# One 1024-column GpSimd subtraction per weight panel in place of two of 512

## The chip, the cores and the metric

The kernel runs on one core of one Trainium2 chip. The metric is the device time of one execution in microseconds, as the median of several runs. A profile is one execution of the same program, recorded by the hardware. Its engines are PE (TensorE matmul), PEld (TensorE weight load), DVE (VectorE), ACT (ScalarE), POOL (GpSimd) and SP (SyncE, which only issues DMAs here).

## The reference

One layer of a hybrid encoder for 2048 prompt tokens and 32 sample tokens, in float32. Cut to what matters:

```python
proj = x @ w_in                                   # 1024 -> q, k, v and a gated part
attn = window_attention(rotary(q), rotary(k), v)  # window 128, sinks
c = silu(layer_norm(depthwise_conv31(glu(u))))
h = layer_norm(ALPHA * x + concat(attn, c) @ w_out)
up = h @ w_up                                     # 1024 -> 5632
f = (silu(conv3(up)[:D_FF]) * conv3(up)[D_FF:]) @ w_down   # 2816 -> 1024
ple = sigmoid(h @ w_pg + b_pg) * (p @ w_pe)
y = layer_norm(ALPHA * h + f + ple)
```

The outputs are y and the last keys, values and convolution states.

## The kernel before

**Split products.** TensorE multiplies in a shortened float32 format. To keep float32 accuracy, every operand is split in two: `hi` is the value cast to the short format, `lo` is what the cast lost, itself in the short format. Each product is made of three matmuls: `w_hi` by `hi` (L483), `w_hi` by `lo` (L484), `w_lo` by `hi` (L485).

**Weight panels.** The tokens are cut into six tiles of 256, 384, 384, 384, 384 and 290 columns (`LENS`, `WIDTH`; the last tile holds 256 prompt tokens, a gap and the sample). For each tile all 106 weight panels are brought in again, so there are 636 panels (`ORDER`), in one fixed order. A panel is 128 partitions by up to 1024 columns: 540 have 1024, 48 have 768 (the third part of `w_down`) and 48 have 256 (`w_pe`). Panel n passes through four engines:

- SP loads it into `w_raw[n % 3]` (L402), after POOL is done with panel n-3.
- ACT casts it into `w_hi[n % 5]` (L577), after PE is done with panel n-5.
- POOL subtracts: `w_lo = w_raw - w_hi` (L434), after the cast. It does so in two halves of the panel's columns, and only the second tells that the panel is done (`w_lo_done`).
- PE waits for `w_lo_done` and runs the group of up to 24 matmuls (`group`).

After its first memsets POOL has nothing else to do. ACT and DVE have these things between the panels: they take PE's results out of PSUM, apply convolution taps, attention, gates and layer norms. Every engine goes through one list (`PLAN`) in the same order, and each runs its own instructions in order.

**Layer norms.** There are three per tile: `cln` on the convolution, `ln1` and `ln2`. Each needs two sums over blocks of partitions. DVE adds the blocks pairwise in SBUF (`tree`, L1059), and PE then multiplies by a constant matrix (`mean`, L550), which adds over the partitions. That small matmul stands in PE's order between two weight groups. The tree of `ln1` or `ln2` has three additions, each waiting for the one ahead of it:

```python
while nb > 1:
    nb //= 2
    ins = dve.tensor_tensor(sq[:, 0:nb, 0:w], src[:, 0:nb, :], src[:, nb:2 * nb, :], ALU.add)
    src = sq[:, :, 0:w]
    if nb > 1:
        own.step(ins)
        own.wait()
```

For 384 columns these are of 1536, 768 and 384 elements per partition, for 256 columns of 1024, 512 and 256. The steps after the first sum are: `centre` (DVE, L1083), `squares` (ACT, L770), the second tree, `mean` again, `root` (ACT, L775), `scale` (DVE, L1095 and L1098), `affine` (ACT, L783), the cast into `hi` (ACT, L787), and `rest` (DVE, L1103), which makes `lo`. For `ln1` it ends with a copy of two halo columns, `tensor_copy(h_lo, h_keep)` (L1109), which lets PE start the up-projection.

**Other DVE instructions that read two SBUF tensors.** These are `turned * sin` of the rotary part (L901), the statistics and the division of attention (L1034, L1042, L1047), the splits into `lo` (L871, L947, L1053, L1103) and L968. Most of the others (L885, L925, L927, L935, L958, L963, L999) read one tensor of SBUF and one of PSUM.

Of the kernel before, what the change touches and what calls it, by code (L numbers as in the profile page):

```python
# [5 lines left out]
F32 = mybir.dt.float32  # L6
F32R = mybir.dt.float32r
ALU = mybir.AluOpType
# [55 lines left out]
MB, WS, RS, FS, XS = 5, 5, 3, 9, 3  # L64
# [152 lines left out]
def blocks_in(e):  # L217
    return len(PARTS[e[2]]) if e[0] == "d" else PB if e[0] == "pe" else KB
# [23 lines left out]
def build(nc, I, O):  # L242
# [3 lines left out]
    def place(name, cols, dt=F32, offset=None):  # L246
        size = int(np.prod(cols)) * 4
        if offset is None:
            offset = at[0]
            at[0] += -(-size // 32) * 32  # L250
        return nc.alloc_sbuf_tensor_at(name, [P, *cols], dt, offset=offset)
# [13 lines left out]
    w_raw = place("w_raw", [RS, 1024])  # L265
    w_hi = place("w_hi", [WS, 1024], F32R)
    w_lo = place("w_lo", [WS, 1024], F32R)
# [47 lines left out]
    w_hi_done, w_lo_done = sem("w_hi_done"), sem("w_lo_done")  # L315
# [78 lines left out]
    with nc.Block() as block:  # L394

        @block.sync
        def _(sp):
            for n, e in enumerate(ORDER):
                if n >= RS:
                    sp.wait_ge(w_lo_done, n - RS + 1)  # L400
                w = blocks_in(e) * P
                sp.dma_start(w_raw[:, n % RS, 0:w], I["panels"][panel_of(e), :, 0:w]).then_inc(raw_in[n % RS], 16)  # L402
            last = LAST % 2
            sp.wait_ge(qk_done, NT * (1 + HB))
            sp.wait_ge(v_done, NT)
            sp.dma_start(O["kp"], k_ext[:, last, K_CACHE - WINDOW:K_CACHE]).then_inc(rows_out, 16)
            sp.dma_start(O["vp"], v_ext[:, last, K_CACHE - WINDOW:K_CACHE]).then_inc(rows_out, 16)
            sp.dma_start(O["ks"][:, WINDOW - DEC:], k_ext[:, last, K_SMP:K_SMP + DEC]).then_inc(rows_out, 16)
            sp.dma_start(O["vs"][:, WINDOW - DEC:], v_ext[:, last, K_SMP:K_SMP + DEC]).then_inc(rows_out, 16)
            sp.wait_ge(glu_done, NT * HB)  # L410
            sp.wait_ge(state_in, 16)
            sp.dma_start(O["glast"][:, 0], g_in[:, :, G_STATE - HALO:G_STATE]).then_inc(rows_out, 16)
            sp.dma_start(O["glast"][:, 1], g_in[:, :, G_END - HALO:G_END]).then_inc(rows_out, 16)
            sp.wait_ge(kept_done, 2 * FB)
            sp.dma_start(O["ulast"], u_last[:]).then_inc(rows_out, 16)
            sp.wait_ge(rows_out, 7 * 16)
            sp.wait_ge(cache_out, 2 * 16)
            sp.wait_ge(y_out, 16 * (NT + 1))

        @block.gpsimd  # L420
        def _(pool):
            pool.memset(zero[:], 0.0)
            pool.memset(h_keep[:], 0.0).then_inc(zero_set, 1)
            pool.memset(k_ext[:, 0, 0:CHUNK], 0.0)
            pool.memset(v_ext[:, 0, 0:CHUNK], 0.0)
            pool.memset(g_in[:, :, 0:HALO], 0.0)
            pool.memset(mean8[:], 1.0 / D_MODEL)
            pool.memset(mean4[:], 1.0 / CONV_W)
            pool.memset(eps[:], EPS).then_inc(const_set, 1)
            for n, e in enumerate(ORDER):  # L430
                w = blocks_in(e) * P
                pool.wait_ge(w_hi_done, n + 1)
                for c in (slice(0, w // 2), slice(w // 2, w)):
                    ins = pool.tensor_tensor(w_lo[:, n % WS, c], w_raw[:, n % RS, c], w_hi[:, n % WS, c].bitcast(F32),  # L434
                                             ALU.subtract)
                ins.then_inc(w_lo_done, 1)

        @block.tensor
        def _(pe):
# [129 lines left out]
        def _(act):  # L569
# [51 lines left out]
            def take_in(e):  # L621
                _, t, k = e
                w = WIDTH[t]
                if k < IN_K and k % 2 == 0:
                    n = t * HB + k // 2
                    computed(act, e)
                    if n >= 2:
                        act.wait_ge(glu_done, n - 1)
                    act.activation(gate[:, n % 2, 0:w], ps[:, bank(e), 0:w], ACT.Sigmoid).then_inc(gate_done, 1)
                elif k == IN_V:  # L630
                    if t:
                        before = LENS[t - 1]
                        act.wait_ge(qk_done, (t - 1) * (1 + HB) + 1)
                        act.wait_ge(v_done, t)
                        act.copy(k_ext[:, t % 2, 0:CHUNK], k_ext[:, 1 - t % 2, before:before + CHUNK])
                        act.copy(v_ext[:, t % 2, 0:CHUNK], v_ext[:, 1 - t % 2, before:before + CHUNK])
                    computed(act, e)
                    for tok, c, cnt in prompt_and_sample(t, CHUNK, K_SMP):
                        ins = act.copy(v_ext[:, t % 2, c:c + cnt], ps[:, bank(e), tok:tok + cnt])
                    ins.then_inc(v_done, 1)  # L640
# [16 lines left out]
            def first_tap(e):  # L657
                _, t, b = e
                w = WIDTH[t]
                half, j = b % 2, b // 2  # L660
                blk = PARAMS["ffn_w"] + 4 * b
                src, n = ps[:, bank(e), :], t * FB + j
                computed(act, e)
                if t == LAST:
                    act.copy(u_last[:, 0, b, :], src[:, GAP:GAP + FHALO])
                    act.copy(u_last[:, 1, b, :], src[:, w:w + FHALO]).then_inc(kept_done, 1)
                    steps.step(act.copy(src[:, FHALO + GAP:FHALO + SMP], u_state[:, b, :]))
                    steps.wait()
                if n >= 2:
                    act.wait_ge(f_lo_done if half else prod_done, n - 1)  # L670
                elif t == 0:
                    act.wait_ge(qk_done, 2 * (1 + HB))
                if j == 0 and 0 < t < LAST:
                    act.wait_ge(qk_done, (t + 2) * (1 + HB))
                act.activation(u_out[:, n % 2, half, 0:w], src[:, 0:w], ACT.Identity, bias=par[:, blk + 3:blk + 4],  # L675
                               scale=par[:, blk:blk + 1]).then_inc(tap0_done, 1)
# [36 lines left out]
            def ple_gate(e):  # L713
                _, t, m = e
                n = t * KB + m
                computed(act, e)
                if n >= 2:
                    act.wait_ge(ple_done, n - 1)
                act.activation(gate[:, n % 2, 0:WIDTH[t]], ps[:, bank(e), 0:WIDTH[t]], ACT.Sigmoid, bias=prm("b_pg", m)
                               ).then_inc(sig_done, 1)  # L720
# [532 lines left out]
```

## Time and profile before

| | |
|---|---|
| median of 3 runs | 2532.82 us (2529.42 to 2537.08) |
| profiled execution | 2529.42 us, its span 2527.6 us |
| PE busy | 2374.0 us (94%) |
| POOL busy | 1599.9 us (63%), 1284 instructions |
| DVE busy | 1470.6 us (58%) |
| ACT busy | 1276.4 us (50%) |
| mean granted TensorE clock | 0.970 |

The span runs from the first to the last instruction of the profiled execution. Busy times of PE are unions of overlapping matmuls. A duration in the profile can include time in which an instruction has started by the record but waits inside: the same form of an instruction then shows several durations.

### The profile page before, as it was taken

To read this page: it belongs to the slowest core of one execution; us is meant where nothing else is said; L and a number is where in the kernel's file an instruction comes from. 1 tells how busy PE (TensorE), PEld (TensorE's weight loads), DVE (VectorE), ACT (ScalarE), POOL (GpSimd) and SP (SyncE) were. 2 spreads that over 40 slices of the span, in tenths; PEclk is the share of its full clock that TensorE was granted. 3 is DMA by queue.
4 is the path that set the end of the run, shared out by engine and by line. 5 is a ranking of instruction groups with operands and counts; after the bars stand their busy time and mean duration, and the time that the engine had idled before them with its cause. 6 is when DMAs were issued, how large, how long until landed. Compare 5 with 4: busy or idle time off the path is not lost.

```text
span 2527.6 us, 38650 instructions
## 1 busy us (share of the span) xinstructions
PE 2374.0 (94%) x15013; PEld 2335.3 (92%) x15013; DVE 1470.6 (58%) x2366; ACT 1276.4 (50%) x2060; POOL 1599.9 (63%) x1284
## 2 busy tenths in 40 slices
PE   7578999899999999999999999999999999979995
PEld 7478999899999989999998999999999999979995
DVE  5835886366676447666644666663566665354433
ACT  4336656455553535645353564445465445456653
POOL 8246787765566667556566655656675665757873
PEclk9789999999999999999999999999999999989998
DMA  6133454544333454333344433334443333525442
GB/s 231 67 102 112 154 176 147 182 129 138 116 120 123 132 166 142 115 117 126 124 143 149 150 114 115 121 119 155 144 159 117 117 126 111 172 96 181 162 148 88
DMA packets 119046, 341.54 MB, mean 135 GB/s; under 512 B 15312, under 2 KB 43600, under 8 KB 118864
## 3 DMA queue, kind: packets, MB, share of 16 engines
q1 hardware_dynamic: 93360, 308.70, 37.2%
q10 hardware_dynamic: 25504, 30.37, 3.7%
q8 instruction: 120, 1.97, 0.3%
q14 instruction: 62, 0.51, 0.1%
HBM read 330.12 MB, written 8.99 MB: 134 GB/s over the span
## 4 chain that ended last, share of the span: by engine, by line
PE 83%; DVE 8%; ACT 4%; issue 2%; POOL 2%; DMA 1%; ACTq 0%; DVEq 0%
PE ps L483 27%; PE ps L485 26%; PE ps L484 26%; DVE sq L1059 2%; POOL w_lo L434 2%; DVE res L999 1%; PE ps L550 1%; PE ps L522 1%; ACT w_hi L577 1%; DMA w_raw<-in_panels 1%; DVE acc L999 1%; PE ps L531 1%; PE ps L541 1%; ACT sq L770 1%; DVE a_lo L871 1%
## 5 line engine op out<-in xcount | busy, mean ns | idle before, releaser
L434 POOL TENSOR_TENSOR w_lo<-w_raw,w_hi 128x512 fp32r<-128x512 f32 (+1 forms) x1272 | 1598.9, 1283 | 891.5 <-ACT w_hi L577 890.2
L577 ACT CAST w_hi<-w_raw 128x1024 fp32r<-128x1024 f32 (+1 forms) x636 | 622.8, 982 | 586.3 <-PE ps L485 447.4
L483 PE MATMUL ps<-h_hi,w_hi 128*128 128x386 f32 (+5 forms) x2496 | 819.4, 328 | 19.5 <-issue 15.9
L484 PE MATMUL ps<-h_lo,w_hi 128*128 128x386 f32 (+5 forms) x2496 | 810.0, 325 | 0.0
L485 PE MATMUL ps<-h_hi,w_lo 128*128 128x386 f32 (+5 forms) x2496 | 809.7, 324 | 0.0
L483 PEld LDWEIGHTS ps<-h_hi,w_hi 128*128 128x128 f32 x2496 | 476.3, 191 | 27.8 <-issue 22.7
L484 PEld LDWEIGHTS ps<-h_lo,w_hi 128*128 128x128 f32 x2496 | 477.0, 191 | 1.8 <-issue 0.6
L485 PEld LDWEIGHTS ps<-h_hi,w_lo 128*128 128x128 f32 x2496 | 476.9, 191 | 0.0
L483 PE MATMUL ps<-f_hi,w_hi 128*128 128x384 f32 (+2 forms) x1264 | 414.8, 328 | 5.5 <-POOL w_lo L434 2.8
L484 PE MATMUL ps<-f_lo,w_hi 128*128 128x384 f32 (+2 forms) x1264 | 408.0, 323 | 0.0
L485 PE MATMUL ps<-f_hi,w_lo 128*128 128x384 f32 (+2 forms) x1264 | 407.7, 323 | 0.0
L675 ACT ACTIVATE u_out<-ps,par 128x384 f32<-128x384 f32 (+2 forms) x264 | 169.9, 643 | 316.0 <-PE ps L485 314.4
L483 PE MATMUL ps<-a_hi,w_hi 128*128 128x384 f32 (+2 forms) x944 | 304.5, 323 | 22.5 <-DVE a_lo L871 12.5
L925 DVE SCALAR_TENSOR_TENSOR u_out<-ps,par,u_out 128x384 f32<-128x384 f32 (+2 forms) x264 | 152.0, 576 | 271.9 <-ACT u_out L675 271.4
L999 DVE SCALAR_TENSOR_TENSOR acc<-ps,par,acc 128x384 f32<-128x384 f32 (+1 forms) x580 | 307.1, 595 | 0.0
L484 PE MATMUL ps<-a_lo,w_hi 128*128 128x384 f32 (+2 forms) x944 | 301.6, 320 | 0.0
L485 PE MATMUL ps<-a_hi,w_lo 128*128 128x384 f32 (+2 forms) x944 | 301.5, 319 | 0.0
L483 PEld LDWEIGHTS ps<-f_hi,w_hi 128*128 128x128 f32 x1264 | 241.2, 191 | 11.3 <-issue 6.0
L484 PEld LDWEIGHTS ps<-f_lo,w_hi 128*128 128x128 f32 x1264 | 241.3, 191 | 1.9 <-issue 1.2
L485 PEld LDWEIGHTS ps<-f_hi,w_lo 128*128 128x128 f32 x1264 | 240.9, 191 | 0.0
L483 PEld LDWEIGHTS ps<-a_hi,w_hi 128*128 128x128 f32 x944 | 180.7, 191 | 24.4 <-issue 21.7
L484 PEld LDWEIGHTS ps<-a_lo,w_hi 128*128 128x128 f32 x944 | 180.6, 191 | 1.0 <-issue 0.3
(118 smaller groups left out, 2001.4 us busy)
## 6 DMA issues: line engine op xcount, KB each, us to landing
w_raw<-in_panels SPq DMA_DIRECT2D x540, 512.0 KB, 3.3
w_raw<-in_panels SPq DMA_DIRECT2D x48, 384.0 KB, 3.0
w_raw<-in_panels SPq DMA_DIRECT2D x48, 128.0 KB, 2.3
xres<-in_xT ACTq DMA_DIRECT2D x32, 192.0 KB, 3.0
out_yT<-res ACTq DMA_DIRECT2D x4, 1536.0 KB, 5.7
a_raw<-in_xT ACTq DMA_DIRECT2D x6, 768.0 KB, 6.6
out_yT<-res ACTq DMA_DIRECT2D x2, 1024.0 KB, 5.0
x_raw<-in_xT ACTq DMA_DIRECT2D x1, 1536.0 KB, 10.2
```

What stands on the lines that cost most here:

```text
L434: ins = pool.tensor_tensor(w_lo[:, n % WS, c], w_raw[:, n % RS, c], w_hi[:, n % WS, c].bitcast(F32), ALU.subtract)
L483: pe.matmul(out, w_hi[:, sl, c], hi, start=k == 0, stop=False)
L484: pe.matmul(out, w_hi[:, sl, c], lo, start=False, stop=False)
L485: mm = pe.matmul(out, w_lo[:, sl, c], hi, start=False, stop=end)
L522: mm = pe.matmul(ps[CHUNK * ab:CHUNK * ab + CHUNK, AUX + kv, h * P + none:(h + 1) * P], q[r, t % 2, h, c:c + CHUNK], k_ext[r, t % 2, c + n ...
L531: mm = pe.transpose(ps[0:keys, AUX + h // HB, h % HB * P:h % HB * P + rows], prob[0:rows, h, 0:keys], ident[0:rows, 0:rows])
L541: mm = pe.matmul(ps[HD * kv:HD * kv + HD, AUX, ab * HB * CHUNK:ab * HB * CHUNK + HB * n], v_tok[0:keys, 2 * u + ab, HD * kv:HD * kv + HD], ...
L577: act.copy(w_hi[:, n % WS, 0:w], w_raw[:, n % RS, 0:w]).then_inc(w_hi_done, 1)
L675: act.activation(u_out[:, n % 2, half, 0:w], src[:, 0:w], ACT.Identity, bias=par[:, blk + 3:blk + 4], scale=par[:, blk:blk + 1]).then_inc( ...
L925: own.step(dve.scalar_tensor_tensor(dst, src[:, 1:1 + w], par[:, blk + 1:blk + 2], dst, ALU.mult, ALU.add))
L999: ins = dve.scalar_tensor_tensor(dst, src, cw, dst, ALU.mult, ALU.add)
L1059: ins = dve.tensor_tensor(sq[:, 0:nb, 0:w], src[:, 0:nb, :], src[:, nb:2 * nb, :], ALU.add)
```

## The change

POOL's subtraction of a panel is issued once, over all of the panel's columns, in place of twice over half of them. The values are the same, and `w_lo_done` is raised once per panel as before. POOL's 1272 subtractions become 636: 540 of 1024 columns, 48 of 768 and 48 of 256. Nothing else in the program is touched.

```diff
             for n, e in enumerate(ORDER):
                 w = blocks_in(e) * P
                 pool.wait_ge(w_hi_done, n + 1)
-                for c in (slice(0, w // 2), slice(w // 2, w)):
-                    ins = pool.tensor_tensor(w_lo[:, n % WS, c], w_raw[:, n % RS, c], w_hi[:, n % WS, c].bitcast(F32),
-                                             ALU.subtract)
-                ins.then_inc(w_lo_done, 1)
+                pool.tensor_tensor(w_lo[:, n % WS, 0:w], w_raw[:, n % RS, 0:w], w_hi[:, n % WS, 0:w].bitcast(F32),
+                                   ALU.subtract).then_inc(w_lo_done, 1)
```

## Rows read from the trace of the kernel before

**Rows 1.** The page: busy time of each engine, and the chain by line.

```profile
PE 2374.0 (94%) x15013; PEld 2335.3 (92%) x15013; DVE 1470.6 (58%) x2366; ACT 1276.4 (50%) x2060; POOL 1599.9 (63%) x1284
...
PE ps L483 27%; PE ps L485 26%; PE ps L484 26%; DVE sq L1059 2%; POOL w_lo L434 2%; DVE res L999 1%; PE ps L550 1%; PE ps L522 1%; ACT w_hi L577 1%; DMA w_raw<-in_panels 1%; DVE acc L999 1%; PE ps L531 1%; PE ps L541 1%; ACT sq L770 1%; DVE a_lo L871 1%
```

**Rows 2.** Who waited for whom: us in total, times, longest.

```profile
PE ps L550 <- DVE sq L1059: 66.3, 13, 14.8
...
PE ps L483 <- POOL w_lo L434: 7.9, 5, 3.0
```

**Rows 3.** POOL's groups by form (busy, mean ns of one), and seven in a row.

```profile
L434 POOL TENSOR_TENSOR w_lo<-w_raw,w_hi 128x512 fp32r<-128x512 f32 x1080 | 1451.6, 1369 | 790.5 <-ACT w_hi L577 789.4
...
L434 POOL TENSOR_TENSOR w_lo<-w_raw,w_hi 128x128 fp32r<-128x128 f32 x96 | 43.3, 472 | 50.0 <-ACT w_hi L577 49.8
...
13.40 8.80 POOL L434 TENSOR_TENSOR w_lo<-w_raw,w_hi 128x512 fp32r<-128x512 f32 x7
```

**Rows 4.** Timeline at 498 to 507 us: start, duration, engine, line, operation.

```profile
498.98 1.75 DVE L871 TENSOR_TENSOR a_lo<-a_raw,a_hi 128x1536 fp32r<-128x1536 f32 x1
...
498.55 2.93 ACT L577 CAST w_hi<-w_raw 128x1024 fp32r<-128x1024 f32 x3
...
499.66 2.20 POOL L434 TENSOR_TENSOR w_lo<-w_raw,w_hi 128x512 fp32r<-128x512 f32 x1 [3.79 <-ACT w_hi L577]
...
501.82 2.78 POOL L434 TENSOR_TENSOR w_lo<-w_raw,w_hi 128x512 fp32r<-128x512 f32 x1
...
504.56 1.97 POOL L434 TENSOR_TENSOR w_lo<-w_raw,w_hi 128x512 fp32r<-128x512 f32 x1
...
501.31 2.17 DVE L1059 TENSOR_TENSOR sq<-sq 128x1536 f32<-128x1536 f32 x1
...
503.51 1.90 DVE L1059 TENSOR_TENSOR sq<-sq 128x768 f32<-128x768 f32 x1
...
505.44 1.50 DVE L1059 TENSOR_TENSOR sq<-sq 128x384 f32<-128x384 f32 x1
```

**Rows 5.** Timeline at 808 us: a tree's last addition while POOL does nothing.

```profile
807.71 0.56 DVE L1059 TENSOR_TENSOR sq<-sq 128x384 f32<-128x384 f32 x1
```

**Rows 6.** Timeline at 484 to 486 us, POOL with halves of 384 columns.

```profile
484.39 1.73 POOL L434 TENSOR_TENSOR w_lo<-w_raw,w_hi 128x384 fp32r<-128x384 f32 x1
...
485.28 1.26 DVE L1059 TENSOR_TENSOR sq<-sq 128x384 f32<-128x384 f32 x1
```

**Rows 7.** Windows of PE idle ahead of L550: engines' busy time, clock; three of nine, sum.

```profile
496.82:507.00 10.18, 0.00 (x1) 0.00 (x1) 9.63 (x8) 5.94 (x6) 7.34 (x4) 0.68 0.30 95
...
1846.36:1848.47 2.11, 0.00 (x2) 0.00 (x1) 2.08 (x3) 0.92 (x1) 2.11 (x2) 1.00 0.00 0
...
2272.19:2275.52 3.33, 0.00 (x1) 0.00 (x1) 3.29 (x3) 1.93 (x5) 3.33 (x3) 0.97 0.37 125
...
sum 37.14, PE 0.02 PEld 0.01 DVE 36.19 ACT 20.19 POOL 33.96; mean PE 0.00 PEld 0.00 DVE 4.02 ACT 2.24 POOL 3.77
```

**Rows 8.** Timeline at 187 to 191 us: a tree with one panel at POOL.

```profile
187.52 3.33 POOL L434 TENSOR_TENSOR w_lo<-w_raw,w_hi 128x512 fp32r<-128x512 f32 x2 [1.30 <-ACT w_hi L577]
192.00 1.29 POOL L434 TENSOR_TENSOR w_lo<-w_raw,w_hi 128x512 fp32r<-128x512 f32 x1 [1.15 <-ACT w_hi L577]
...
186.81 4.32 DVE L1059 TENSOR_TENSOR sq<-sq 128x1024 f32<-128x1024 f32 x3
```

**Rows 9.** Timeline around the halo copy, at 209 and 2237 us.

```profile
209.92 1.12 DVE L1109 CAST h_lo<-h_keep 128x16 fp32r<-128x16 f32 x1
...
208.59 2.42 POOL L434 TENSOR_TENSOR w_lo<-w_raw,w_hi 128x512 fp32r<-128x512 f32 x1 [4.28 <-ACT w_hi L577]
...
2237.36 0.58 PE L483 MATMUL ps<-h_hi,w_hi 128*128 128x292 f32 x1 [9.17 <-issue]
```

**Rows 10.** Timeline at 59 us, DVE's rotary product.

```profile
58.77 1.55 DVE L901 TENSOR_TENSOR turned<-turned,sin 128x256 f32<-128x256 f32 x1
```

**Rows 11.** A window after PE's wait at 936 us, columns as in rows 7.

```profile
941.20:944.10 2.90, 2.90 (x7) 2.30 (x8) 0.38 (x1) 0.56 (x1) 2.90 (x3) 0.50 0.33 85
```

## The prediction

> **What bounds the kernel now.** I read the page first: PE is busy for 94% of the span, and 79% of the chain that ended last are its three matmul lines [rows 1]. So only what makes PE wait can change the time much. The page also shows POOL busy for 63%: it is not the bound of the kernel, and on the chain it has 2%, some 43 us of 2527.6 [rows 1]. The list of waits says for whom PE waits. It waited 7.9 us for POOL's panels, and 66.3 us for DVE's additions of L1059, in 13 waits [rows 2]. Subtractions of POOL are thus hardly waited for; additions of DVE are. Next I put DVE and POOL side by side in the timeline, where PE waits for such a tree.
>
> The reader is to see a handing over in rows 4. POOL's first half begins at 499.66 by the record and ends at 501.86, 2.20 us later, where seven halves in a row take 8.80 us, 1.26 each [rows 3]. It has waited inside: DVE's L871 ran until 500.73, and POOL ended 1.13 us after that. DVE's first addition (501.31) ends at 503.48. POOL's next half, begun by the record at 501.82, ends at 504.60, again 1.12 after DVE's end. DVE's second addition ends at 505.41, 0.81 after POOL's; POOL's third half ends at 506.53, 1.12 after that, and DVE's third addition at 506.94 [rows 4]. The third lasts 1.50 us here, and 0.56 when POOL does nothing [rows 5]. So a DVE addition with two SBUF inputs and a POOL subtraction never run at once. Each waits until the other's instruction has ended. As DVE's next addition needs the semaphore of the one before, POOL gets in between each time. With halves of 384 columns the third addition lasts 1.26, so it waited 0.70 instead of 0.94 [rows 5, 6]: the wait grows with the length of POOL's instruction.
>
> **What the change does, step by step.**
>
> 1. *POOL's own time.* A half of 512 columns takes 1.257 us in a row (8.80 / 7), one of 128 takes 0.451 (43.3 / 96) [rows 3]. That is 2.10 ns a column and 0.18 us fixed. One of 1024 is not in the trace. The line gives 0.18 + 2.15 = 2.33 us, against 2.51 for two halves. Its lower bound is 2.15 (no fixed part), its upper one the two halves' 2.51, or more if long instructions are worse than the line. I take 2.33: the save is 0.18 us a panel, 0.11 ms in all, nearly all of it off the path. On the chain POOL has 43 us [rows 1], at most 34 halves or 17 panels: 17 x 0.18 = 3.1 us. Part of those 43 us are waits for DVE, so I take **-2 us** (0 to -3.1).
>
> 2. *The trees PE waits for.* Where DVE waits for POOL's half, it will wait for a panel: 2.33 - 1.257 = 1.07 us more a wait, if another panel has been cast by the time of the next one. There are nine trees for whose last addition PE waits and in which DVE waits for POOL. In them PE does nothing for 37.14 us, DVE works for 36.19 and POOL for 33.96 [rows 7]. In four trees (at 497, 936, 1371 and 1807 us) three panels lie ready. In rows 4 their casts take 2.93 us from 498.55 on, so the last is ready at 501.48. Before, DVE waited there for three halves, one and a half panels; after, it waits for three panels: 3 x 1.07 = 3.2 us each, 12.8 in all. In the trees at 1846 and 2216 us DVE waits twice, a second panel is cast before the second addition ends, and the first addition meets no POOL: 2 x 1.07 = 2.1 each, 4.3 in all. The tree at 2252 is one of these, but its first addition now waits for the end of a panel's second half, which comes 0.18 earlier: 2.0. At 2272 the first addition waits for the first half of the second of two panels in a row, so it gets 1.07 less 2 x 0.18 = 0.7 more, then twice 1.07: 2.9. At 190 only one panel is there: POOL's two halves lie between the three additions, and the next begins at 192.00, after 1.15 us without work [rows 8]. One wait of a panel takes the place of two of a half: about 0.1. Sum: 12.8 + 4.3 + 2.0 + 2.9 + 0.1 = **22.1 us**. PE has nothing else in these stretches, as its order holds it at L550, so all of it lies on the path. What is late next is everything behind: weight groups, then casts that wait for PE. They move together, so later stalls keep their length. The last two trees (2500 us on) and those at 129 to 134 us meet no POOL and keep their time.
>
> 3. *Trees with slack.* 23 of the 36 trees end before PE comes to them. There the same waits grow by 0 to 2.1 us. Most end over 2 us ahead, a few less than 1. I take **+1 us** (0 to +8).
>
> 4. *The halo copy.* L1109 copies two columns in 1.12 us because POOL's half got in behind L1103 (208.59 + 2.42 = 211.01, the copy ends at 211.04) [rows 9]. PE waits for it at 211 and at 2237 us, the second time after 9.17 us of nothing [rows 9]. POOL's instruction begins there as the first of its panel, so 1.07 twice: **+2.1 us** (0 to 2.1). In the four tiles between, PE has groups of the next tile's input projection to run.
>
> 5. *The first 70 us.* DVE's rotary products wait too: L901 at 58.77 takes 1.55 us [rows 10], about 1 us of it waiting, and DVE is what PE waits for at 61 to 69 us. Three such waits; where POOL is in the first half of a panel the wait grows by 1.07, in the second half it shrinks by 0.18. **+1.5 us** (-0.5 to +3.2). The waits of attention around 230 to 300 us meet mostly second halves: 0.
>
> 6. *The clock.* After PE's wait at 936 us the granted clock is 0.50 for the 2.9 us from 941.2 on [rows 11]: it costs half of them. The long waits have this already. Where a wait of 2 or 3 us grows by 2 (2216, 2252), a like stretch can be new: 1.45 us each. I take **+1.5 us** (0 to +8).
>
> 7. *SP and PE.* SP loads a slot when POOL is done with a panel. Whoever waited for the second half now waits for the whole, 0.18 earlier or some 1 to 3 us later in the trees, where PE stands anyway. **0 us**.
>
> Sum: -2 + 22.1 + 1 + 2.1 + 1.5 + 1.5 = **+26 us**. The profiled execution took 2529.42 us with a span of 2527.6 (1.8 us around it), so it would become 2555.6. The median shown is 3.4 us higher, 2532.8, so my number is **2559 us**, 1.0% slower.
>
> The Trainium skill has a rule for this, in "SBUF — State Buffer", section "Who interferes with whom": a DVE instruction with two SBUF inputs contends with a GpSimd one that reads SBUF, and whoever starts first holds the shared pair for its whole instruction while the other fully blocks. For 384 and 512 columns the trace agrees (0.70 and 0.94 us of waiting). For 1024 no row shows it; by the rule step 2 is 22.1 us, and were the pair given up half way, step 2 would be about 0.
>
> **The rivals.**
>
> *Nothing to see (same).* The handing over comes at some fixed number of columns and not at the instruction's end, or the trees seldom have a second panel waiting. For it: at 190 us the price is 0.1. Then it is 9 x 0.1 - 2 = -1 us: 2531.7. Against it: the wait follows POOL's length in both forms [rows 5, 6], and in the four long stalls the casts lie ready [rows 4].
>
> *More than the sum (slower still).* The terms of steps 3 and 6 reach their ends: trees with slack hold PE too, and the low clock follows more waits. 22.1 + 8 + 2.1 + 3.2 + 8 - 0 = +43 us: 2576. For it: 23 trees with slack in a kernel where PE is never free. Against it: most trees with slack end over 2 us ahead, and the longest stall has its share of low clock already (0.68 on the mean) [rows 7].
>
> *POOL's pace decides (faster).* If panels are late for PE, each gives 0.18 us. It decides from 7.6 / 0.18 = 42 panels more on the path than DVE loses, and at most 17 are there [rows 1]. With DVE's waits unchanged the time would be 2532.8 - 3.1 = 2529.7; only if all 636 counted would it be 114 us less. PE's waits for POOL are 7.9 us in all [rows 2], which speaks against it. A gain past 0.3% would need a fixed part much larger than the line gives, say 2525 us.
>
> *A long subtraction is worse than two (slower).* Were one of 1024 to take 2.8 us instead of 2.33, each wait would grow by 1.5 and POOL would lose some 5 us on the path: 22.1 x 1.5 / 1.07 + 5 + 5 = +41: 2574. Nothing in the forms of 128 and 512 says so.
>
> **How the numbers follow.** Forecast (2545 to 2570) 0.66; slower still 0.12; a long subtraction is worse 0.05; same 0.12; faster 0.05. About 0.3%, 7.6 us, is what a measurement of this kernel can tell from no change. The likeliest gives 2559. From 2540 up to 2580 lie the forecast, most of "slower still", and cases in which only the four long stalls grow (12.8 - 2 = +11, 2544). Outside are same and faster (0.17) and a rest above. Slower 0.83, same 0.12, faster 0.05.
>
> **What would show it.** Step 1: POOL has 636 subtractions, 2.3 to 2.35 us each when nothing holds them, and its busy time apart from waits falls by 0.11 ms. Step 2: the second and third additions of the nine trees last about 3.0 and 2.6 us instead of 1.9 and 1.5, and PE's waits ahead of L550 rise from 66.3 us to about 88. At 190 us the second lasts longer, and the third 0.42. Step 4: L1109 takes 2.2 us. Step 6: more stretches at clock 0.50. It would be wrong if DVE's additions keep their lengths, if the stalls grow but shrink elsewhere by as much, or if PE waits for w_lo in new places.

## The result, and the profile after

The kernel with one subtraction per panel takes **2574.07 us** (median of 4 runs, 2570.93 to 2574.41), the kernel before 2534.24 us (4 runs, 2529.42 to 2537.08). The ratio is 1.0156, with a 95% interval of 1.0138 to 1.0175: it is 39.8 us slower. The profiled execution took 2572.75 us with a span of 2570.9 us, 43.3 more than that of before, whose profiled execution was the fastest of its four. The changed lines are fewer, so L1059 is now L1057, L550 is L548, L483 to L485 are L481 to L483, L434 is L433, L1109 is L1107, L1047 is L1045 and L901 is L899.

The page, as in [rows 1]: busy time of each engine, and the chain by line.

```profile
PE 2384.2 (93%) x15013; PEld 2344.2 (91%) x15013; DVE 1530.2 (60%) x2366; ACT 1276.0 (50%) x2060; POOL 1490.0 (58%) x648
...
PE ps L481 27%; PE ps L483 26%; PE ps L482 26%; DVE sq L1057 4%; PE ps L548 1%; DVE res L997 1%; POOL w_lo L433 1%; PE ps L520 1%; ACT w_hi L575 1%; PE ps L529 1%; PE ps L539 1%; DMA w_raw<-in_panels 1%; ACT h_raw L781 1%; DVE a_lo L869 1%; ACT sq L768 0%
```

POOL is busy for 109.9 us less and has a smaller share of the chain (1.0% after 1.7%, which the page rounds to 1% and 2%). DVE, of which nothing was changed, is busy for 59.6 us more, with as many instructions: the additions have gone from 2.2% of the chain to 3.5%. PE is busy for 10.2 us more for the same 15013 matmuls, and stands for 33.1 us more.

Who waited for whom, as in [rows 2]:

```profile
PE ps L548 <- DVE sq L1057: 91.5, 15, 14.8
...
PE ps L481 <- POOL w_lo L433: 23.4, 5, 10.2
PE ps L529 <- DVE prob L1045: 19.1, 5, 9.4
...
PE ps L520 <- DVE ps L1135: 12.3, 1, 12.3
```

The wait for the additions is 25.2 us longer than in [rows 2]. The second row looks as if PE now waited for panels (23.4 instead of 7.9), but 18.1 of it are two waits for the halo copy, shown below. In them the panel's semaphore came last by the record; in the kernel before the same two stood as "issue" [rows 9]. Without them PE waits 5.3 us for panels, less than the 7.9 of before. The same care is needed wherever this row is read below.

POOL's groups by form, as in [rows 3]:

```profile
L433 POOL TENSOR_TENSOR w_lo<-w_raw,w_hi 128x1024 fp32r<-128x1024 f32 x540 | 1357.2, 2520 | 925.2 <-ACT w_hi L575 924.8
L433 POOL TENSOR_TENSOR w_lo<-w_raw,w_hi 128x768 fp32r<-128x768 f32 x48 | 96.6, 2018 | 60.5 <-ACT w_hi L575 60.5
L433 POOL TENSOR_TENSOR w_lo<-w_raw,w_hi 128x256 fp32r<-128x256 f32 x48 | 36.3, 757 | 57.0 <-ACT w_hi L575 57.0
```

The timeline of the tree of [rows 4], now from 513 us on (start, duration):

```profile
513.45 3.27 POOL L433 TENSOR_TENSOR w_lo<-w_raw,w_hi 128x1024 fp32r<-128x1024 f32 x1 [3.93 <-ACT w_hi L575]
...
515.10 3.25 DVE L1057 TENSOR_TENSOR sq<-sq 128x1536 f32<-128x1536 f32 x1
...
516.69 3.85 POOL L433 TENSOR_TENSOR w_lo<-w_raw,w_hi 128x1024 fp32r<-128x1024 f32 x1
...
518.38 2.98 DVE L1057 TENSOR_TENSOR sq<-sq 128x768 f32<-128x768 f32 x1
...
520.51 3.05 POOL L433 TENSOR_TENSOR w_lo<-w_raw,w_hi 128x1024 fp32r<-128x1024 f32 x1
521.39 2.58 DVE L1057 TENSOR_TENSOR sq<-sq 128x384 f32<-128x384 f32 x1
```

It is the pattern of [rows 4] with longer teeth. The three additions lasted 2.17, 1.90 and 1.50 us there; here 3.25, 2.98 and 2.58, each 1.08 more. The ends alternate: POOL's first panel at 516.72, DVE's first addition at 518.35, POOL's second at 520.54, DVE's second at 521.36, POOL's third at 523.56, DVE's third at 523.97.

Windows of PE idle ahead of L548, the nine of [rows 7]: first, second, last, and the sum.

```profile
511.94:524.02 12.08, 0.01 (x1) 0.00 (x0) 12.01 (x8) 4.61 (x5) 10.10 (x3) 0.64 0.30 102
953.22:962.02 8.80, 0.00 (x1) 0.01 (x1) 8.73 (x5) 2.33 (x2) 8.32 (x3) 0.64 0.37 119
...
194.69:195.56 0.87, 0.00 (x1) 0.00 (x1) 0.78 (x2) 0.84 (x2) 0.00 (x0) 1.00 0.08 28
sum 59.91, PE 0.04 PEld 0.04 DVE 59.37 ACT 19.65 POOL 53.81; mean PE 0.00 PEld 0.00 DVE 6.60 ACT 2.18 POOL 5.98
```

The sum was 37.14 [rows 7], so it grew by 22.8 us. The tree with one panel ready, as in [rows 8]:

```profile
191.75 2.75 POOL L433 TENSOR_TENSOR w_lo<-w_raw,w_hi 128x1024 fp32r<-128x1024 f32 x1 [1.44 <-ACT w_hi L575]
...
192.28 2.76 DVE L1057 TENSOR_TENSOR sq<-sq 128x512 f32<-128x512 f32 x1
...
195.08 0.42 DVE L1057 TENSOR_TENSOR sq<-sq 128x256 f32<-128x256 f32 x1
```

One long wait takes the place of two, and the third addition is free. The halo copy (all six), and PE behind the last of them, as in [rows 9]:

```profile
L1107 DVE CAST h_lo<-h_keep x6: 2195/2263/2266, 214.3 to 2272.1; 128x16 fp32r<-128x16 f32 x6
...
2274.38 0.58 PE L481 MATMUL ps<-h_hi,w_hi 128*128 128x292 f32 x1 [10.24 <-POOL w_lo L433]
```

Other products of two SBUF tensors, and PE behind them. The first is the product of [rows 10]; then that small addition (now L1040) and the division of attention, the last f_lo ahead of an up-projection, and a tree that had slack before:

```profile
57.26 2.12 DVE L899 TENSOR_TENSOR turned<-turned,sin 128x256 f32<-128x256 f32 x1
...
72.92 0.69 PE L520 MATMUL ps<-k_ext,q 64*64 64x64 f32 x5 [12.32 <-DVE ps L1135]
...
243.81 1.11 DVE L1040 TENSOR_TENSOR sden<-ssum,sesk 128x8 f32<-128x8 f32 x1
...
245.19 3.17 DVE L1045 TENSOR_TENSOR prob<-prob,sinv 128x1024 f32<-128x1024 f32 x1
...
248.41 0.44 PE L529 MATMUL ps<-ident,prob 128*128 128x128 f32 x2 [3.83 <-DVE prob L1045]
...
344.17 0.36 PE L481 MATMUL ps<-h_hi,w_hi 128*128 128x258 f32 x1 [1.87 <-DVE f_lo L938]
...
406.37 0.59 PE L548 MATMUL ps<-sq,mean 128*128 128x384 f32 x1 [1.76 <-DVE sq L1057]
```

In the kernel before, PE waited 8.39 us at the first of these places, 1.86 at the division, 0.28 at the f_lo, and did not stop at the tree. Ahead of the division stands a small addition with two SBUF inputs (L1042), 0.16 us long:

```profile
69.44 0.48 PE L522 MATMUL ps<-k_ext,q 64*64 64x64 f32 x3 [8.39 <-DVE ps L1137]
...
238.84 0.16 DVE L1042 TENSOR_TENSOR sden<-ssum,sesk 128x8 f32<-128x8 f32 x1
...
239.27 2.01 DVE L1047 TENSOR_TENSOR prob<-prob,sinv 128x1024 f32<-128x1024 f32 x1
...
241.34 0.33 PE L531 MATMUL ps<-ident,prob 128*128 128x128 f32 x1 [1.86 <-DVE prob L1047]
```

The granted clock has two levels here, 1.0 (2.4 GHz) and 0.50 (1.2 GHz). It stands at 0.50 behind the stall at 953 us, as in [rows 11], where the stretch was 2.90 us long:

```profile
962.03:965.90 3.87, 3.87 (x10) 3.26 (x11) 0.40 (x1) 0.56 (x1) 0.00 (x0) 0.50 0.42 135
```

Where the 43.3 us between the two profiled spans are, from PE's idle stretches in both traces:

| place | before | after | difference | forecast |
|---|---|---|---|---|
| nine trees with a stall | 37.14 | 59.91 | +22.8 | +22.1 |
| halo copy, 209 and 2264 us | 15.92 | 18.07 | +2.2 | +2.1 |
| rotary part, 61 us | 8.39 | 12.32 | +3.9 | +1.5 |
| division of attention, 244 to 311 us | 3.72 | 8.30 | +4.6 | 0 |
| f_lo at 342 us | 0.28 | 1.87 | +1.6 | none |
| trees with slack, 405 and 502 us | 0 | 2.45 | +2.4 | +1 |
| late panels, without the halo waits | 7.9 | 5.3 | -2.6 | -2 |
| what is left (-1.5 of it at 356 us) | | | -1.7 | none |
| PE idle, all | 153.6 | 186.7 | +33.1 | |
| PE busy (clock) | 2374.0 | 2384.2 | +10.2 | +1.5 |

The row of the rotary part varies from trace to trace, as the experiments below show. The stall there is 8.4 to 9.9 us in the five traces whose first 22 panels are halves (before, whole_near, whole_tile0, hold_halves, swap_hold; 9.3 on the mean), and 11.4 to 12.5 in the four with whole ones (after, whole_far, whole_head, hold_whole; 12.0 on the mean). So +2.7 is a better figure for that row than the +3.9 of this pair.

### The profile page after: what moved, and what is told of

The parts are those of the page before. It is cut to its first block, busy times and chain, and to the rows that moved or that the text cites. A ratio compares the mean times of both kernels' runs of the same rounds, so it can differ in the third digit from the quotient of the medians.

```text
span 2570.9 us, 38014 instructions
## 1 busy us (share of the span) xinstructions
PE 2384.2 (93%) x15013; PEld 2344.2 (91%) x15013; DVE 1530.2 (60%) x2366; ACT 1276.0 (50%) x2060; POOL 1490.0 (58%) x648
## 3 DMA queue, kind: packets, MB, share of 16 engines
q8 instruction: 120, 1.97, 0.3%
## 4 chain that ended last, share of the span: by engine, by line
PE 83%; DVE 10%; ACT 4%; issue 1%; POOL 1%; DMA 1%; ACTq 0%; DVEq 0%
PE ps L481 27%; PE ps L483 26%; PE ps L482 26%; DVE sq L1057 4%; PE ps L548 1%; DVE res L997 1%; POOL w_lo L433 1%; PE ps L520 1%; ACT w_hi L575 1%; PE ps L529 1%; PE ps L539 1%; DMA w_raw<-in_panels 1%; ACT h_raw L781 1%; DVE a_lo L869 1%; ACT sq L768 0%
## 5 line engine op out<-in xcount | busy, mean ns | idle before, releaser
L433 POOL TENSOR_TENSOR w_lo<-w_raw,w_hi 128x1024 fp32r<-128x1024 f32 (+1 forms) x636 | 1489.0, 2349 | 1042.7 <-ACT w_hi L575 1042.3
L481 PE MATMUL ps<-h_hi,w_hi 128*128 128x386 f32 (+5 forms) x2496 | 821.5, 329 | 22.8 <-POOL w_lo L433 20.9
L483 PE MATMUL ps<-h_hi,w_lo 128*128 128x386 f32 (+5 forms) x2496 | 811.9, 325 | 0.0
L481 PEld LDWEIGHTS ps<-h_hi,w_hi 128*128 128x128 f32 x2496 | 478.5, 192 | 31.0 <-POOL w_lo L433 22.1
L483 PEld LDWEIGHTS ps<-h_hi,w_lo 128*128 128x128 f32 x2496 | 479.0, 192 | 0.0
L481 PE MATMUL ps<-f_hi,w_hi 128*128 128x384 f32 (+2 forms) x1264 | 415.8, 329 | 2.5 <-POOL w_lo L433 1.7
L483 PE MATMUL ps<-f_hi,w_lo 128*128 128x384 f32 (+2 forms) x1264 | 408.4, 323 | 0.0
L481 PE MATMUL ps<-a_hi,w_hi 128*128 128x384 f32 (+2 forms) x944 | 305.0, 323 | 21.4 <-DVE a_lo L869 12.4
L483 PE MATMUL ps<-a_hi,w_lo 128*128 128x384 f32 (+2 forms) x944 | 302.0, 320 | 0.0
L481 PEld LDWEIGHTS ps<-f_hi,w_hi 128*128 128x128 f32 x1264 | 242.0, 191 | 8.1 <-issue 4.9
L483 PEld LDWEIGHTS ps<-f_hi,w_lo 128*128 128x128 f32 x1264 | 241.4, 191 | 0.0
L481 PEld LDWEIGHTS ps<-a_hi,w_hi 128*128 128x128 f32 x944 | 181.2, 192 | 23.3 <-issue 21.6
## 6 DMA issues: line engine op xcount, KB each, us to landing
x_raw<-in_xT ACTq DMA_DIRECT2D x1, 1536.0 KB, 11.4
```

The lines of the kernel that those rows point to most:

```text
L433: pool.tensor_tensor(w_lo[:, n % WS, 0:w], w_raw[:, n % RS, 0:w], w_hi[:, n % WS, 0:w].bitcast(F32), ALU.subtract).then_inc(w_lo_done, 1)
L481: pe.matmul(out, w_hi[:, sl, c], hi, start=k == 0, stop=False)
L483: mm = pe.matmul(out, w_lo[:, sl, c], hi, start=False, stop=end)
```

## The experiments

Eleven kernels were run. In the diffs `parts` is the number of equal parts of a panel that POOL's loop goes over: 2 in the kernel before, 1 in the changed one. Each time is compared with runs of the kernel before on the same chip (medians 2532.81 to 2534.24 us).

| kernel | ratio to before [95%] | us from before |
|---|---|---|
| the change | 1.0156 [1.0138, 1.0175] | +39.8 |
| whole_near | 1.0092 [1.0079, 1.0105] | +23.5 |
| whole_far | 1.0067 [1.0054, 1.0080] | +16.2 |
| whole_head | 1.0012 [1.0003, 1.0021] | +2.3 |
| whole_tile0 | 1.0040 [1.0027, 1.0052] | +9.5 |
| quarters | 0.9996 [0.9984, 1.0009] | -0.6 |
| hold_whole | 0.9974 [0.9963, 0.9985] | -7.4 |
| hold_halves | 0.9923 [0.9910, 0.9937] | -19.8 |
| swap_hold | 0.9910 [0.9896, 0.9923] | -22.9 |
| halves_drained | 1.0013 [1.0004, 1.0022] | +3.8 |
| quarters_drained | 1.0126 [1.0111, 1.0142] | +33.1 |
| all_three | 1.0103 [1.0089, 1.0117] | +26.8 |

**Where the loss is made: whole panels near the nine trees alone, and everywhere else alone.** The nine trees meet the panels around 36, 129, 235, 341, 447, 456, 552, 559 and 562; four panels around each are in `NEAR`, 35 in all, as one panel (561) stands near two of them.

```diff
+NEAR = {h + d for h in (36, 129, 235, 341, 447, 456, 552, 559, 562) for d in range(-1, 3)}
-parts = 2
+parts = 1 if n in NEAR else 2       # whole_near
+parts = 2 if n in NEAR else 1       # whole_far
```

> The kernel before, but with one whole subtraction for the 36 panels that POOL handles around the nine stalls of the layer norm trees (panel numbers 35 to 38, 128 to 131, 234 to 237, 340 to 343, 446 to 449, 455 to 458, 551 to 554, 558 to 564), halves elsewhere. Theory A (a DVE addition waits until POOL's instruction has ended, and a whole one holds it 1.07 us longer at each handing over): the nine stalls grow from 37.1 to about 60 us as in the changed kernel, and low clock behind them costs some 5 to 8 us more, so 26 to 32 us slower than before, over half of the change's 40 us in 6% of the panels. Theory B (PE gets w_lo later because a whole subtraction delays it): the loss is spread over all panels in proportion, about 2 us here. Theory C (every DVE instruction is slowed a little by longer POOL instructions, wherever it is): likewise about 2 to 5 us here.

> The complement: halves for the 36 panels around the nine stalls, one whole subtraction for all others. Theory A: the nine stalls stay at 37 us; what is left of the change is the first 70 us (+4), the attention of the first tile (+5), the halo copy (+2), small new stalls (+3) and their clock, so 10 to 16 us slower than before. Theories B and C: nearly the whole 40 us.

whole_near: 2556.27 us, 23.5 more than before, a little under the 26 to 32 expected. The nine stalls sum to 60.9 us (59.9 in the changed kernel). PE's waits for additions, and for panels:

```profile
PE ps L553 <- DVE sq L1062: 90.0, 13, 14.8
...
PE ps L486 <- POOL w_lo L437: 6.2, 4, 3.0
```

whole_far: 2549.01 us, 16.2 more, and here the waits for additions are near those of before. Of the 25.8 us of waits for panels 18.1 are again the two halo waits:

```profile
PE ps L553 <- DVE sq L1062: 69.6, 15, 14.7
...
PE ps L486 <- POOL w_lo L437: 25.8, 7, 10.2
```

What follows: 35 panels of 636 carry 23.5 of the 39.8 us, and the other 601 carry 16.2. The two sum to 39.7. Each is known to some 3 us, and within that they don't act on each other. The nine trees are the largest term, and there is a second one of two thirds of its size.

**The second term cut up.** whole_head has whole panels for the first 22 panels alone (the first 70 us), whole_tile0 for panels 22 to 114 without those near the first tree.

```diff
-parts = 2
+parts = 1 if n < 22 else 2                          # whole_head
+parts = 1 if 22 <= n < 115 and n not in NEAR else 2 # whole_tile0
```

> Whole subtractions for the first 22 panels alone (the first 75 us), halves elsewhere. Theory A: DVE's rotary products (L901) wait for a whole panel; PE's wait for DVE at 61 us grows from 8.4 to about 12 us, and the kernel is 3 to 5 us slower than before. If instead the first 75 us are set by weights or loads, it is within 1 us of before or faster.

> Whole subtractions for panels 22 to 114 without 35 to 38 (about 80 to 445 us: attention, up-projection and down-projection of the first tile), halves elsewhere. Theory A: both waits of PE for the division of attention grow by 2 us, one new of 0.6, the halo copy 1.1, new stalls at 342 and 404 us 3.5, and low clock behind them 2 to 4 us: 10 to 14 us slower than before. A rival, that the rest of the change is spread over all six tiles: 2 to 3 us.

whole_head: 2536.12 us, +2.3 where 3 to 5 were expected, and PE's stall at 62 us lasts 11.66 us instead of 8.39. whole_tile0: 2543.35 us, +9.5 where 10 to 14 were expected, with PE's stalls of 3.82, 3.83 and 0.64 us behind the division of attention and 7.84 us behind the halo copy, as in the changed kernel (3.83, 3.83, 0.64, 7.83), and 1.82 and 1.76 us where f_lo and the tree at 405 us are late. So of the 16.2 us, some 2.3 come from the rotary part, 9.5 from the first tile's other products and 4.4 from all the rest, of which the halo copy at 2264 us is 1.07 and the clock behind it some more.

**The mechanism taken away: POOL held off the nine trees.** With whole panels, POOL waits ahead of the panel that would meet the tree until DVE has ended it. No work is left out, and the subtractions come later.

```diff
+if n in HOLD:      # the panels named above; the tree of that tile
+    pool.wait_ge(sum_done or sqsum_done, number of that layer norm + 1)
+parts = 1          # hold_whole; 2 in hold_halves
```

> The changed kernel (one whole subtraction per panel everywhere), and POOL in addition waits with nine panels (36, 129, 235, 341, 447, 456, 552, 559, 562) until the tree of additions that PE waits for is finished. The output is the same. Theory A: in the nine trees no DVE addition waits for POOL; the stalls of PE go from 59.9 us to about 18, and with less low clock the kernel is some 42 to 50 us faster than the changed one, 2524 to 2534 us, about equal to the kernel before or a little faster. Theory B (POOL late is what hurts): POOL starts nine panels 3 us later, so it becomes slower than the changed kernel by up to 25 us. Theory C: no change against the changed kernel.

> The kernel before (halves everywhere), with POOL waiting with the nine panels 36, 129, 235, 341, 447, 456, 552, 559, 562 until the tree that PE waits for is finished. Theory A (DVE's additions wait out POOL's instruction): DVE's waits in the nine trees, about 19 us with halves, go away as with whole panels, so the nine stalls end at about 20 us in both, and the kernel takes 2510 to 2516 us, 17 to 23 less than before. Against the run with whole panels and the same waits (2525) it is 10 to 16 us faster, the same as whole panels cost outside the nine trees (16). Theory B (the wait of POOL helps by itself, for instance by moving loads): the gain over the kernel before would be as large as with whole panels over the changed kernel, 49 us.

hold_whole: 2525.37 us, faster than before with POOL's long instruction everywhere. The stalls, with the windows' last columns as in [rows 7]; the sum is of six, as the other three are down to 0, 0.26 and 0.10 us:

```profile
510.62:516.99 6.37, 0.01 (x1) 0.00 (x0) 6.30 (x8) 4.44 (x5) 0.00 (x0) 0.73 0.01 5
945.50:949.02 3.52, 0.00 (x1) 0.00 (x0) 3.45 (x5) 2.33 (x2) 0.00 (x0) 1.00 0.00 0
...
sum 20.52, PE 0.02 PEld 0.01 DVE 20.14 ACT 15.78 POOL 0.00; mean PE 0.00 PEld 0.00 DVE 3.36 ACT 2.63 POOL 0.00
```

POOL is busy for 0.00 us in them. The three additions at 513 us, one row in the timeline, and POOL behind them:

```profile
513.60 3.34 DVE L1067 TENSOR_TENSOR sq<-sq 128x1536 f32<-128x1536 f32 x3
...
517.08 4.70 POOL L442 TENSOR_TENSOR w_lo<-w_raw,w_hi 128x1024 fp32r<-128x1024 f32 x2 [9.30 <-DVE sq L1067]
```

They take 3.34 us with their semaphores between them, against 8.87 in the changed kernel (515.10 to 523.97). POOL's panels that meet no DVE last 4.70 / 2 = 2.35 us: the number that step 1 needed. The 9.30 us are POOL's idle time ahead of its panel, against 3.93 in the changed kernel, so the hold adds some 5 us of it. That costs PE nothing: its waits for panels are 25.3 us here and 25.8 in whole_far, which has no hold, with 18.1 us of halo waits in both. The nine stalls went from 59.9 to 20.9 us, 39.0 less, and the profiled span from 2570.9 to 2522.5, 48.4 less. PE's idle time fell by 37.4 us in all, and its busy time by 11.0 (to 2373.2 us), as less of it stands at clock 0.50 (mean granted clock 0.973 after 0.962).

hold_halves: 2514.07 us against 2533.85, with 24.5 us in the nine stalls, where about 20 were expected. With the trees out of the way, whole panels still cost 11.3 us against halves (2525.37 and 2514.07), which is the second term again, a part of it.

**Shorter pieces: quarters.**

```diff
-parts = 2
+parts = 4
```

> Every panel in four subtractions of a quarter of its columns. Theory A: each handing over costs 0.54 us less than with halves, so the nine stalls shrink from 37.1 us by about 10 to 12, the halo copy by 1; POOL's fixed time grows by 2 x 0.18 us a panel (2.87 us a panel), which is some 6 us where POOL is on the chain, more in the first tile, where a group of PE takes 2.8 us. Net -10 to +10 us against the kernel before, but PE's waits for L1059 fall clearly and those for w_lo rise. Theory B and C: shorter instructions only help, by 10 us and more, with no rise of waits for w_lo.

2532.25 us: no gain. The nine stalls fell from 37.1 to 32.0 us, which is the way the mechanism has it but half of the 10 to 12 us expected, and new stalls came, of 6.52 us at 328 us and 3.59 at 395. PE ahead of the up-projection, and what the chain shows ahead of it:

```profile
334.51 0.55 PE L484 MATMUL ps<-h_hi,w_hi 128*128 128x258 f32 x1 [6.52 <-DVE f_lo L941]
```

```profile
322.25 8.77 DVE a_lo L1054
```

```profile
314.75 14.65 POOL L435 TENSOR_TENSOR w_lo<-w_raw,w_hi 128x256 fp32r<-128x256 f32 x21
```

DVE's a_lo takes 1.75 us when it is free, in this kernel too. Here it began at 322.25 and lasted 8.77, while POOL ran 21 quarters one behind the other from 314.75 to 329.40. It got in only when POOL had no more: 331.02 - 329.40 = 1.62. So "DVE waits for the end of POOL's instruction" is not the whole rule. Here it waited for the rest of a train of short ones, some 7 us. The same happened to L1022 at 388 us (6.67 us long) and to L902 at 1871 (4.34). These are exceptions: the median of the 24 L1022 is 0.56 us and that of the 30 L902 is 0.55. In the middle of another train an L902 waited for one quarter only:

```profile
995.62 0.69 DVE L902 TENSOR_TENSOR turned<-turned,sin 128x384 f32<-128x384 f32 x1
...
989.60 9.39 POOL L435 TENSOR_TENSOR w_lo<-w_raw,w_hi 128x256 fp32r<-128x256 f32 x13
```

The twelve runs of quarters also lie further apart (2524.04 to 2542.26 us) than the eighteen of the kernel before beside them (2529.26 to 2535.74). Long waits that come in one execution and not in the next would do that; it was not shown.

The Trainium skill, "GPSIMD Engine Reference", section "Instruction dispatch", says that consecutive Pool instructions are no barrier between GpSimd's cores: one begins the next while others still work on the last. The trace agrees as far as it goes: in this train the quarter begun at 322.40 starts 0.06 us before the one ahead of it ends (322.46). By that, what DVE waits for need never be free between two quarters that wait for nothing, and only completion ahead of a semaphore would open it for certain. It can't be the whole cause, as the quarters around 995 us overlap too and let DVE in. The next experiment tests what a semaphore wait does.

**A wait between POOL's instructions.** Each subtraction waits for the semaphore of the one before it. quarters_drained and halves_drained do only this; all_three has quarters_drained, the holds and the halo copy of swap_hold.

```diff
+for k in range(PARTS_N):            # 4; 2 in halves_drained
+    if n or k:
+        pool.wait_ge(w_lo_done, n * PARTS_N + k)
+    pool.tensor_tensor(... part k ...).then_inc(w_lo_done, 1)
-pe.wait_ge(w_lo_done, n + 1)
+pe.wait_ge(w_lo_done, PARTS_N * (n + 1))
```

> Quarters of a panel as in quarters, but POOL waits for its own semaphore ahead of each subtraction, so that it never has two in a row without a wait between them. Theory (DVE was starved at 322, 388 and 1871 us in quarters because POOL's instructions followed one another with no wait between): DVE's a_lo at about 322 us lasts under 3 us instead of 8.77, PE's stalls of 6.52 and 3.59 us behind it are gone or under 2 us, PE's waits ahead of the mean stay at 65 us or below, and the time is 2520 to 2530, against 2532 for quarters. Rival (POOL starves DVE whenever it has work ready, a wait between or not): a_lo stays over 6 us and the time stays at 2532 or, with 1900 waits more, above it. Second rival (the waits cost POOL itself 0.1 us or more each, so that its panels come late): PE's waits for w_lo grow over 20 us and the time passes 2540.

> The control: the halves of the kernel before, with POOL's wait for its own semaphore ahead of each. Theory: halves had few such starvings, so only the price of the wait shows: a run of seven halves takes about 9.2 us instead of 8.80, PE's waits ahead of the mean stay near 66 us, and the time is within 5 us of before. Rival (the wait itself lets DVE in also ahead of POOL's next half in the trees, so that a tree meets POOL less often): PE's waits ahead of the mean fall below 55 us and the time by over 8 us.

> Quarters with POOL's wait for its own semaphore, POOL held off the nine trees, and the halo copy issued ahead of the long subtraction, all in one. If the three parts add: hold and swap gave 2511, and free quarters take 0.2 us less from each wait of a DVE instruction elsewhere than halves, so 2500 to 2508. If POOL's extra fixed time and waits eat that: 2509 to 2516. If quarters starve DVE even so: above 2516.

The long wait is gone, as expected. Minimum, median and maximum of the six a_lo of this line in quarters, and then in quarters_drained:

```profile
L1054 DVE TENSOR_TENSOR a_lo<-a_raw,a_hi x6: 1215/2200/8771, 117.6 to 2014.7; 128x1536 fp32r<-128x1536 f32 x4, 128x1024 fp32r<-128x1024 f32 x1, 128x1160 fp32r<-128x1160 f32 x1
```

```profile
L1056 DVE TENSOR_TENSOR a_lo<-a_raw,a_hi x6: 1216/1759/1759, 121.6 to 2026.9; 128x1536 fp32r<-128x1536 f32 x4, 128x1024 fp32r<-128x1024 f32 x1, 128x1160 fp32r<-128x1160 f32 x1
...
328.33 1.76 DVE L1056 TENSOR_TENSOR a_lo<-a_raw,a_hi 128x1536 fp32r<-128x1536 f32 x1 [0.97 <-ACT a_hi L768]
...
321.70 14.76 POOL L438 TENSOR_TENSOR w_lo<-w_raw,w_hi 128x256 fp32r<-128x256 f32 x16
```

The same a_lo now runs in the middle of a train of 16 quarters (321.70 to 336.46) and takes 1.76 us. PE's stalls behind it are 1.51 and 2.77 us instead of 6.52 and 3.59; the second was to be under 2, and the waits for additions, to be 65 us at most, are 69.5. The time I expected was wrong by 36 us at its nearest end: 2566.35 us instead of 2520 to 2530. It is the second rival that came true, POOL's pace. Sixteen quarters in a row in quarters, and in quarters_drained:

```profile
12.14 11.23 POOL L435 TENSOR_TENSOR w_lo<-w_raw,w_hi 128x256 fp32r<-128x256 f32 x16 [1.11 <-ACT w_hi L578]
```

```profile
12.05 13.32 POOL L438 TENSOR_TENSOR w_lo<-w_raw,w_hi 128x256 fp32r<-128x256 f32 x16 [0.77 <-ACT w_hi L580]
...
PE ps L486 <- POOL w_lo L438: 43.6, 26, 8.6
...
PE ps L486 20%; PE ps L488 20%; PE ps L487 20%; POOL w_lo L438 15%; DMA w_raw<-in_panels 2%; DVE sq L1062 1%; ACT w_hi L580 1%; PE ps L553 1%; PE ps L525 1%; DVE a_lo L874 1%; ACT sq L773 0%; PE ps L544 0%; PE ps L534 0%; ACT res L786 0%; DVE res L1086 0%
```

A quarter costs 0.83 us instead of 0.70, and a panel 3.3 instead of 2.8. PE's matmuls of 258 columns start every 0.12 us in the changed kernel (54 of them from 265.46 to 271.96 us), so a group of 24 takes 2.9 us there: less than POOL's panel now takes. POOL has 15% of the chain. Of the 43.6 us of waits for panels 14.9 are the two halo waits, which quarters has under "issue"; that leaves 28.8 instead of 8.5. PE is busy for 13.4 us more (2391.5 and 2378.1).

halves_drained took 2536.99 us, +3.8, with PE's waits for additions at 66.6 us: the wait costs 0.13 us a half here too (eight in a row 11.14 us, 10.12 in the kernel before), and changes nothing in the trees. all_three took 2560.02 us. I had put times above 2516 down to starving; in the profile it is POOL's pace again (31.4 us of waiting for panels, none of them halo waits, and 15% of the chain).

**The halo copy out of the way.** The copy of two columns reads and writes nothing that the long subtraction (L1103) touches, so it can be issued ahead of it. Both raise `h_ready`, and PE waits for two.

```diff
+dve.tensor_copy(h_lo[:, :, 0:FHALO], h_keep[:]).then_inc(h_ready, 1)
 (L1103, the long subtraction).then_inc(h_ready, 1)
-own.step(ins); own.wait()
-dve.tensor_copy(h_lo[:, :, 0:FHALO], h_keep[:]).then_inc(h_ready, 1)
```

> Halves, POOL's nine waits, and in addition the copy of the two halo columns is issued ahead of the subtraction into h_lo and no longer behind it (both raise h_ready). Theory A: POOL can no longer get in between them, so PE's two waits there are 1.1 us shorter each: 2 to 3 us faster than the same kernel without the swap, 2507 to 2514 us, the fastest here. If the copy was late for another reason, no difference.

2510.96 us (with hold and halves), 3.1 less than hold_halves, and the fastest of all here: 0.9% faster than the kernel before. The copy, all six of them:

```profile
L1112 DVE CAST h_lo<-h_keep x6: 175/176/178, 206.7 to 2216.4; 128x16 fp32r<-128x16 f32 x6
```

It takes 0.18 us instead of 1.12 (2.2 in the changed kernel, where PE waits for it), and PE's waits there are 5.69 and 8.10 us instead of 6.75 and 9.17, 1.06 and 1.07 less.

## Why the prediction was right, and where it was off

I forecast 2559 us (2540 to 2580), slower, and it was 2574.07, slower and inside the range, though past the 2545 to 2570 in which I had put the forecast itself. The mechanism and its main term were right. The sum, +26 for a measured +39.8, was 14 us too low, for terms that I had sized too small or left out. Between the two profiled executions it is 17 us, of which the clock is 8.7 and attention 4.6.

- **Step 1, POOL's own time.** 2.33 us for a free panel; 2.35 measured (hold_whole). The rival in which a long subtraction is worse than two is out, and so is that in which POOL's pace decides. PE's waits for late panels shrank by 2.6 us, for 2 forecast (0 to 3.1).
- **Step 2, nine trees.** +22.1 forecast, +22.8 measured, and +23.5 when whole panels stand there alone (whole_near). Each wait in the long trees grew by 1.08 us, for 1.07 forecast. Single trees were less exact: the one at 512 us grew by 1.9 and not 3.2, since its tree began 3.16 us after PE had stopped and not 4.49; those at 1875 and 2312 grew by 3.25 and 3.59, and not 2.1 and 2.9. These three also vary by themselves: in whole_near they grew by 3.6, 2.2 and 3.9, and in whole_far, where they have halves, by -1.5, 1.1 and 1.2. The sum is steadier than its parts. By the Trainium skill ("SBUF — State Buffer", "Who interferes with whom") whoever holds the shared pair keeps it for its whole instruction; the trace agrees for 1024 columns as well, by 1.08 us a wait.
- **Nothing to see.** Out: no hand-over at a fixed column, as the waits follow the length.
- **Step 3, trees with slack.** +1 forecast, +2.4 measured (405 and 502 us), within its bounds.
- **Step 4, the halo copy.** +2.1 forecast, +2.2 measured; the two copies that PE waits for take 2.2 us, as forecast.
- **Step 5, the first 70 us and attention.** The step that failed, in its part on attention. For the rotary part I had +1.5 us, with +3.2 as its end; the stall grew by 3.9 in this pair of traces, by 2.7 between the means of all of them, and whole_head has +2.3 on the whole time. For attention I had written "meet mostly second halves: 0"; PE stands 4.6 us longer there. The f_lo at 342 us, which was in no step, adds 1.6. L1047 lasted 2.01 us before and 3.17 after, and the small addition L1042 ahead of it, which met no POOL before, 0.16 and 1.11: 2.1 us together, where PE's wait grew by 1.97. I had looked at which half of a panel the one long product met. But in a chain of DVE instructions with a semaphore between them POOL can get in at each, and the waits grow like those of the trees. whole_tile0 puts 9.5 us on this one tile, clock included.
- **Step 6, the clock.** The largest miss in size, and past its own end: +1.5 forecast, +8 at most, and PE is busy for 10.2 us more. A mean granted clock of 0.970 between the levels 1.0 and 0.50 is 0.060 x 2527.6 = 152 us at 0.50; 0.962 is 0.076 x 2570.9 = 195. Part of that falls into PE's own idle time, so the 43 us more cost 10.2 and not half of 43. I had counted new stretches only; the old ones grew as well, as the 2.90 us at 941 became 3.87 us. hold_whole, in which the stalls are short, has PE busy for 2373.2 us: the clock comes back with the stalls.
- **Step 7.** 0, and nothing speaks against it: hold_whole delays POOL by some 5 us at a tree and PE doesn't wait longer for panels.
- **The rivals that came near.** "A long subtraction is worse than two" gave 2574, the measured number, and that is chance: it wants 2.8 us a panel, and a free one takes 2.35. "More than the sum" gave 2576 with steps 3 and 6 at their ends. The clock went past its end (10.2 for 8), step 3 stayed far from its own (2.4 for 8), and attention, for which it had nothing, made up most of the rest. So that number is partly luck too.

What stays open: the 4.4 us of whole_far that are in neither of its two parts were not tried by themselves, and neither was the -1.7 us that is left in the table.

## What to carry to other kernels

Ask of each GpSimd instruction that reads SBUF whom it makes wait: the price of one is up to its whole length, paid at each DVE instruction of two SBUF inputs in a chain with semaphores, and paid by the bound engine only where that chain is what it waits for. Fewer and longer instructions there save their fixed part on an engine that nobody waits for, and lengthen each of those waits. Neither length was the remedy here: whole, halves and quarters all lost to putting GpSimd's work after the chain with one wait (hold_halves, -19.8 us), and a small independent copy ahead of the long instruction (swap_hold, -3.1 more, of which 2.1 are in the two waits that it was made for).

## What the runs showed of the hardware beyond what was expected

- A train of GpSimd's subtractions with no wait between them can hold off a DVE instruction of two SBUF inputs for the rest of the train: 8.77 us instead of 1.75 with quarters of 256 columns. It did so three times in one execution; most others got in after one quarter (0.69 us at 995). With a semaphore wait between them the same instruction ran in 1.76 us in the middle of the train. Halves of 512 columns let DVE in at their ends in [rows 4], though no wait stands between the two of a panel; what sets the difference was not tried.
- That wait costs GpSimd 0.13 us an instruction, at 256 columns (0.83 for 0.70 us) and at 512 (1.39 for 1.27).
- A cast of 16 elements per partition with one SBUF input waits for GpSimd like the additions: 0.18 us free, 1.12 behind a half and 2.2 behind a panel.
- Not affected are DVE instructions with one tensor in SBUF and one in PSUM: `u_out` (L927 before, L925 after) has a median of 0.62 us in both traces.
